# The recurrence of a hybrid decoder layer: where the state chain's step stands in each round on TensorE and VectorE

### What is the reference?

```python
    def step(state, inp):
        r_t, w_t, k_t, v_t, kk_t, a_t = inp
        sa = jnp.einsum('bhvk,bhk->bhv', state, -kk_t)
        state = (state * w_t[:, :, None, :]
                 + sa[..., None] * (kk_t * a_t)[:, :, None, :]
                 + v_t[..., None] * k_t[:, :, None, :])
        return state, jnp.einsum('bhvk,bhk->bhv', state, r_t)
    xs = tuple(jnp.moveaxis(t, 1, 0) for t in (r_h, w_h, k_h, v_h, kk, a_h))
    s0 = jnp.zeros((B, RW_HEADS, RW_HEAD_DIM, RW_HEAD_DIM), jnp.float32)
    _, ys = lax.scan(step, s0, xs)
```

### What does the change do?

On TensorE the whole front part is moved ahead of the chain's step, behind the level part. On VectorE the second half of the front part (z, the scan L, the product k2, at positions -11 to -9) is moved ahead of the chain's step, which becomes the last part of the round. The unread product that stood ahead of the chain's step at positions -11, -7, -5 and -3 is dropped, with the early take of its bank; the one in the level part stays. What is computed stays the same.

```diff
--- before.py
+++ after.py
@@ -744,10 +744,66 @@
                         for p in H:
                             ins = e.matmul(out=pT[p, s], lhsT=P[p, s], rhs=TT[p, s], start=True, stop=True)
                     ins.then_inc(*inc("rwkv_pe", ("PT", k) + u))
-            ahead = None
-            if chain is not None and front is not None and front[1] in (-11, -7, -5, -3):
-                ahead = self.take(e, R, ({-11: ("zp", 1), -7: ("tv",), -5: ("tk_",), -3: ("tb",)}[front[1]]) + (b, front[0]))
-                busy(ahead)
+            if front is not None:
+                j, o = front
+                u = (b, j)
+                g, tt, h = j // 8, (j % 8) // 2, j % 2
+                hp = 2 * g + h
+                sl = slice(tt * 512, (tt + 1) * 512)
+                if o in (-12, -11, -10):
+                    k = o + 12
+                    w3 = self.wrkv[h][:].rearrange("p (j c n) -> p j c n", j=3, c=8)
+                    if k == 0 and tt == 0:
+                        e.wait_ge(*at("wrkv", b, hp))
+                    project(w3[:, k], tt, ("zp", k) + u)
...
+                if o == -8:
+                    pt = self.take(e, R, ("kn",) + u)
+                    e.wait_ge(*at("sq", *u))
+                    e.matmul(out=pt[:, :], lhsT=bones[:], rhs=self.sq[:], start=True, stop=True).then_inc(*inc("rwkv_pe", ("kn",) + u))
+                if o == -7:
+                    e.wait_ge(*at("vb", *u))
+                    turned(self.vb, self.cen, ("tv",) + u)
+                    pt = self.take(e, R, ("bo",) + u)
+                    e.wait_ge(*at("rk", *u))
+                    e.matmul(out=pt[:, :], lhsT=bones[:], rhs=self.rk[:], start=True, stop=True).then_inc(*inc("rwkv_pe", ("bo",) + u))
+                if o == -5:
+                    e.wait_ge(*at("Kt", *u))
+                    turned(self.Kt, self.id2, ("tk_",) + u)
...
+                if o == -2:
+                    RA = self.RA[j % 5][:].rearrange("p (c n) -> p c n", c=8)
+                    pt = self.take(e, R, ("nn",) + u)
+                    for c in range(8):
+                        s = slice(c * 64, c * 64 + 64)
+                        for p in H:
+                            ins = e.matmul(out=pt[p, s], lhsT=RA[p, c, 0:64], rhs=self.Bt[p, s], start=True, stop=True)
+                    ins.then_inc(*inc("rwkv_pe", ("nn",) + u))
             if chain is not None:
                 q, c, sub = chain
                 k = (b, q, c)
@@ -789,66 +845,6 @@
                         for p in H:
                             ins = e.matmul(out=C[p, o], lhsT=self.bt[j % 5][p, s], rhs=self.U[n % 4][p, h * 64:h * 64 + 64], start=False, stop=True)
                     ins.then_inc(*inc("rwkv_pe", ("pS",) + k))
-            if front is not None:
-                j, o = front
...
-                if o in (-12, -11, -10):
-                    k = o + 12
-                    w3 = self.wrkv[h][:].rearrange("p (j c n) -> p j c n", j=3, c=8)
-                    if k == 0 and tt == 0:
-                        e.wait_ge(*at("wrkv", b, hp))
-                    project(w3[:, k], tt, ("zp", k) + u, ahead)
...
-                    turned(self.vb, self.cen, ("tv",) + u, ahead)
...
-                    turned(self.Kt, self.id2, ("tk_",) + u, ahead)
...
-                        turned(self.Bt, self.id2, ("tb",) + u, ahead)
...
-                            ins = e.matmul(out=pt[p, s], lhsT=RA[p, c, 0:64], rhs=self.Bt[p, s], start=True, stop=True)
-                    ins.then_inc(*inc("rwkv_pe", ("nn",) + u))
             if ys is not None:
                 q, c = ys
                 n = q * 8 + c
@@ -1101,6 +1097,37 @@
                 v.wait_ge(*at("PT", k, *u))
                 v.wait_ge(*at("T", k - 1, *u))
...
+            if front is not None:
+                j, o = front
+                u = (b, j)
+                hp = 2 * (j // 8) + j % 2
+                if o == -11 and j == 0:
+                    v.wait_ge(*at("sgt", b, 3))
+                    v.wait_ge(*at("SG", b, 3))
+                if o in (-11, -10, -9):
+                    k = o + 11
+                    ci = k * 4 + hp
+                    z = (self.zr, self.zk, self.zv)[k]
+                    v.wait_ge(*at("pm", k, *u))
+                    v.wait_ge(*at("pc", k, *u))
+                    if j > 0:
+                        if k == 0:
+                            v.wait_ge(*at("Rt", b, j - 1))
+                        if k == 1:
+                            v.wait_ge(*at("kk", b, j - 1))
+                            v.wait_ge(*at("sq", b, j - 1))
+                        if k == 2:
+                            v.wait_ge(*at("vb", b, j - 1))
+                    v.scalar_tensor_tensor(out=z[:], in0=R.bank(("zp", k) + u)[:, :], scalar=omm[:, ci:ci + 1], in1=self.pm[k][:, 0:512], op0=ALU.mult, op1=ALU.add).then_inc(*done(("z", k) + u, ("free", "m", ("zp", k) + u)))
+                if o == -10:
+                    v.wait_ge(*at("lw", *u))
+                    if j > 0:
+                        v.wait_ge(*at("e3", b, j - 1))
+                    v.tensor_tensor_scan(out=self.L[:], data0=self.c["scanmask"][:], data1=self.lw[:], initial=0.0, op0=ALU.mult, op1=ALU.add).then_inc(*done(("L",) + u))
+                if o == -9:
+                    v.wait_ge(*at("tk", *u))
+                    v.wait_ge(*at("z", 1, *u))
+                    v.scalar_tensor_tensor(out=self.tk[:], in0=self.tk[:], scalar=1.0, in1=self.zk[:], op0=ALU.add, op1=ALU.mult).then_inc(*done(("k2",) + u))
             if chain is not None:
                 q, c, sub = chain
                 k = (b, q, c)
@@ -1132,37 +1159,6 @@
                         v.wait_ge(*at("y", b, (n - 3) // 8, (n - 3) % 8))
                     Gb = self.GC[q % 3][:].rearrange("p (h c) -> p h c", h=2)[:, :, c:c + 1].broadcast_to([128, 2, 64])
                     v.tensor_tensor(out=self.SB[(n + 1) % 4][:].rearrange("p (h v) -> p h v", h=2), in0=self.tmp[:].rearrange("p (h v) -> p h v", h=2), in1=Gb, op=ALU.mult).then_inc(*done(("Sb",) + k))
-            if front is not None:
-                j, o = front
...
-                    v.scalar_tensor_tensor(out=self.tk[:], in0=self.tk[:], scalar=1.0, in1=self.zk[:], op0=ALU.add, op1=ALU.mult).then_inc(*done(("k2",) + u))
 
     def sp_lat(self, e, b):
         for tt in range(4):
```

More of the change, by code:

```diff
@@ L746, in pe_rwkv @@
                     ins.then_inc(*inc("rwkv_pe", ("PT", k) + u))
-            ahead = None
-            if chain is not None and front is not None and front[1] in (-11, -7, -5, -3):
-                ahead = self.take(e, R, ({-11: ("zp", 1), -7: ("tv",), -5: ("tk_",), -3: ("tb",)}[front[1]]) + (b, front[0]))
-                busy(ahead)
+            if front is not None:
[10 more added lines that the diff above has]
+                    project(w3[:, k], tt, ("zp", k) + u)
+                if h == 0 and o in (-12, -6):
+                    if j == 0 and o == -12:
+                        e.wait_ge(*at("WAt", b, 3))
+                        e.wait_ge(*at("WAa", b, 3))
+                        e.wait_ge(*at("lora"))
+                    for x in ((o + 12) // 6,):
+                        hs = slice((hp + x) * 128, (hp + x + 1) * 128)
+                        pt = self.take(e, R, ("pw", b, j + x))
+                        e.matmul(out=pt[:, :], lhsT=self.waup[0:64, hs], rhs=self.WA[0:64, sl], start=True, stop=True).then_inc(*inc("rwkv_pe", ("pw", b, j + x)))
+                        pt = self.take(e, R, ("pa", b, j + x))
+                        e.matmul(out=pt[:, :], lhsT=self.waup[64:128, hs], rhs=self.WA[64:128, sl], start=True, stop=True).then_inc(*inc("rwkv_pe", ("pa", b, j + x)))
+                if o == -8:
[11 more added lines that the diff above has]
+                    turned(self.Kt, self.id2, ("tk_",) + u)
+                if o in (-4, -3):
+                    src = (self.Kt, self.Bt)[o + 4]
+                    if o == -4:
+                        e.wait_ge(*at("A", *u))
+                    else:
+                        e.wait_ge(*at("Bt", *u))
+                        turned(self.Bt, self.id2, ("tb",) + u)
+                    RA = self.RA[j % 5][:].rearrange("p (c n) -> p c n", c=8)
+                    for half in range(2):
+                        key = (("sk", "sb")[o + 4], half) + u
+                        pt = self.take(e, R, key)
+                        for c in range(4):
+                            cc = half * 4 + c
+                            for p in H:
+                                ins = e.matmul(out=pt[p, c * 128:c * 128 + 128], lhsT=src[p, cc * 64:cc * 64 + 64], rhs=RA[p, cc, :], start=True, stop=True)
+                        ins.then_inc(*inc("rwkv_pe", key))
+                if o == -2:
+                    RA = self.RA[j % 5][:].rearrange("p (c n) -> p c n", c=8)
+                    pt = self.take(e, R, ("nn",) + u)
+                    for c in range(8):
+                        s = slice(c * 64, c * 64 + 64)
+                        for p in H:
```

(2 more changed lines are left out.)

### What does the profiler show before the change?

How to read it: one execution, slowest core, us unless ns; L and a number is a source line. 1 busy time by engine, 2 the same in 40 slices (tenths; PEclk the granted TensorE clock), 3 DMA queues, 4 the chain that set the end, 5 groups by cost and what they waited for, 6 DMA issues and landing times.

```text
span 3362.5 us, 70385 instructions; the slowest of 8 cores (3301.6 to 3362.5 us)
## 1 busy us (share of the span) xinstructions
PE 2242.4 (67%) x22765; PEld 1171.5 (35%) x23063; DVE 1647.0 (49%) x2924; ACT 1569.5 (47%) x2952; POOL 768.0 (23%) x1037
## 2 busy tenths in 40 slices
PE   3777777347888995267777743788799714888800
PEld 1444445213333442134444431333344302444400
DVE  4566566543332343455666646333234433444468
ACT  3555555135883332256556622488533302444533
POOL 1233333000001101123333310000110114454344
PEclk9798898579999998578989956999899956999955
DMA  7545322100003459452432210100235956766689
GB/s 144 65 59 77 52 47 40 29 10 9 7 3 38 55 157 93 94 87 59 68 64 45 59 26 8 13 7 5 29 38 144 120 67 227 258 243 228 219 266 312
DMA packets 179676, 299.98 MB, mean 89 GB/s; under 512 B 115555, under 2 KB 124259, under 8 KB 173184
## 3 DMA queue, kind: packets, MB, share of 16 engines
q0 software_dynamic: 129728, 172.43, 26.3%
q1 hardware_dynamic: 49600, 123.02, 15.7%
HBM read 409.85 MB, written 117.74 MB: 157 GB/s over the span
## 4 chain that ended last, share of the span: by engine, by line
PE 46%; DVE 15%; issue 13%; DMA 11%; ACT 9%; POOL 2%; POOLq 1%; DVEq 1%; another core or an unknown queue 1%; SPq 1%; ACTq 1%; PEldq 0%
PE ps L1454 7%; PE ps L679 4%; DMA g_x<-x 4%; PE ps L1378 4%; PE ps L1367 3%; PE ps L1834 3%; DMA e_W<-wbf,e_WI 2%; PE ps L1857 2%; DMA e_XA<-x1s 2%; PE ps L1538 2%; PE ps L1464 2%; PE ps L1459 2%; DMA a_x<-x 2%; PE ps L1355 1%; ACT m_PT L1389 1%
## 5 line engine op out<-in xcount | busy, mean ns | idle before, releaser
L1389 ACT ACTIVATE m_PT<-ps 128x512 bf16<-128x512 f32 (+3 forms) x640 | 290.6, 539 | 77.5 <-PE ps L1369 54.3
L1378 PE MATMUL ps<-m_PT,m_V 128*128 128x512 bf16 (+3 forms) x618 | 217.0, 354 | 64.1 <-ACT m_PT L1389 48.5
L1454 PE MATMUL ps<-p_hT,g_wg 128*128 128x512 bf16 x1000 | 234.4, 384 | 25.9 <-DMA g_wbm<-w_bml 24.3
L1367 PE MATMUL ps<-m_QT,m_KT 128*128 128x512 bf16 (+3 forms) x634 | 218.9, 353 | 9.3 <-DVE m_yml L1423 7.0
L1834 PE MATMUL ps<-e_W,e_XT 128*128 128x512 bf16 x722 | 181.7, 391 | 45.0 <-DMA e_W<-wbf,e_WI 17.0
L679 PE MATMUL ps<-p_hT,r_wrkv 128*128 128x512 bf16 x708 | 188.0, 413 | 15.3 <-issue 11.3
L1495 DVE SCALAR_TENSOR_TENSOR g_t<-g_t,ps 128x512 f32<-128x512 f32 x128 | 88.1, 688 | 218.9 <-PE ps L1459 202.4
L1482 ACT ACTIVATE g_t<-ps 128x512 f32<-128x512 f32 x128 | 76.5, 597 | 216.9 <-PE ps L1454 205.1
L1968 DVE CAST e_Y<-ps 128x512 bf16<-128x512 f32 x95 | 65.7, 692 | 186.5 <-PE ps L1857 103.9
L1867 ACT ACTIVATE e_XT<-ps 128x1024 bf16<-128x1024 bf16 x95 | 97.3, 1025 | 127.0 <-issue 59.5
L1454 PEld LDWEIGHTS ps<-p_hT,g_wg 128*128 128x128 bf16 x1024 | 101.2, 99 | 148.5 <-issue 31.0
(11 more groups left out here) (322 smaller groups left out, 5788.7 us busy)
## 6 DMA issues: line engine op xcount, KB each, us to landing
wbf<-w_all POOLq DMA_DIRECT2D x32, 1536.0 KB, 11.0
ysd<-e_Y SPq DMA_DIRECT2D x95, 256.0 KB
a_x<-x SPq DMA_DIRECT2D x32, 512.0 KB, 4.8
g_x<-x SPq DMA_DIRECT2D x32, 512.0 KB
x1s<-o_acc SPq DMA_DIRECT2D x32, 512.0 KB, 12.6
e_XA<-x1s SPq DMA_DIRECT2D x32, 512.0 KB
out<-f_OT SPq DMA_DIRECT2D x32, 512.0 KB
g_wg<-w_in POOLq DMA_DIRECT2D x32, 256.0 KB, 4.9
```

The costliest lines, as they stand in the source:

```text
L1367: ins = e.matmul(out=pt[:, c0:512], lhsT=self.KTm[h % 2][:, kb * 128:(kb + 1) * 128], rhs=self.QT[h % 2][:, qt * 512 + c0:(qt + 1) * 512], ...
L1378: e.matmul(out=po[:, c0:512], lhsT=V[:, kb, h // 2, h % 2 * 64:h % 2 * 64 + 128], rhs=self.PT[n % NPT][:, c0:512], start=kb == 0, stop=kb ...
L1389: e.activation(out=self.PT[n % NPT][:, c0:512], in_=self.R_s.bank(("s", b, n))[:, c0:512], func=AF.Exp, scale=ATT_SCALE).then_inc(*inc("at ...
L1454: ins = e.matmul(out=pt[:, :], lhsT=w[:, c, :], rhs=hTv[:, c, sl], start=c == 0, stop=c == 7)
```

### How long did it take before?

| | us |
|---|---|
| median of 3 runs (lowest, highest) | 3338.73 (3313.34, 3402.45) |
| the profiled execution | 3364.02 |
| its span on the slowest core, core 4 | 3362.5 |
| spans of the 8 cores | 3301.6 to 3362.5 |
| TensorE busy, mean granted clock of core 4 | 2242.4 (67%), 0.849 |
| VectorE busy | 1647.0 (49%) |
| ScalarE busy | 1569.5 (47%) |

### What was expected?

The prediction took the two recurrence stages as bound by what one engine waits for from another, in a fixed order of rounds. Its terms, 20 + 25 - 28 = 17 us less, took 3338.7 us to 3322 us; range 3265 to 3385 us.

### Did it help?

The edit cost 2.1% of the run time.

The changed kernel takes 3397.74 us (median of 4 runs, 3384.86 to 3410.76) beside 3335.14 us for the kernel before (median of 4 runs). The ratio is 1.021, 95% interval 1.0138 to 1.0282: slower by some 62 us, which is clear of the noise, while the interval leaves open whether it is more than 2%.

A forecast was written before the change was run, and what follows sets the result against it.

The forecast's parts named there:

- waits that the front part would fill: TensorE's waits for U ahead of pS, positions -7 and -4: 64 places at perhaps 0.4 us, about 25 us less.
- the 104 unread products: Dropped from TensorE in the recurrence stages: 44 us of work, about half, 20 us, expected back.
- 28 us on for position -9: At position -9 px comes about 1 us later in some 28 units, waiting for SB: 28 us more.
- The clock as the way to the slower side: TensorE's granted clock in the recurrence stages falls one tenth without unread products: about 3405 us; slower by over 2% 0.15.

### Why was the prediction wrong?

The forecast was 17 us faster, 3322 us; the kernel became some 62 us slower (ratio 1.021, interval 1.0138 to 1.0282).

**The main cause.** TensorE's new order. At three of twelve positions (-10, -7 and -4; at -1 TensorE's front part is empty) the chain's product pS now stands behind the front part's products and behind whatever these wait for. VectorE idles until pS is there, with pieces of the front part behind it in its line: its idle time ahead of tmp, which reads pS, went from 18.1 to 51.7 us on core 4. Shown in the length of the two recurrences (1102 us before, 1158 us with the change, mean of the 8 cores of one execution each): with the same instructions as before and only the order changed, 1153 us; with everything changed but TensorE's order, 1128 us; with TensorE's new order but pS ahead of the front part again, 1129 us, a ratio of 1.0073 (1.0038 to 1.0107), and VectorE idles 20.6 us ahead of tmp; with TensorE's part alone, the dropped products included, 1180 us and the whole slowdown, 1.0209. So of the 56 us, 30 are TensorE's order on top of the rest, all of it gone within the scatter when pS is ahead. The other 26 are the dropped products and VectorE's order.

**The step that failed: waits that the front part would fill, put down as a gain.** The sum took 25 us off because at positions -7 and -4 TensorE would have something to do while it waits for U. Two kernels that differ only in whether pS stands ahead of the front part at these two positions took 1129 and 1150 us: the term was a cost of 21 us. TensorE's wait for U did shrink about as forecast, from 69.2 to 50.1 us, and its waits for XB (27.4 to 13.9) and SB (43.1 to 65.1) with it came to 10.6 us less. But a shorter wait on TensorE was no shorter recurrence, because filling it meant that pS was issued later than it could be, in one even unit at position -10 4.05 us after the level's first waited product instead of 0.69 us, and VectorE waited instead.

**The sum term by term.** The second step that failed: the 104 unread products were to give 20 us back, half of their 44 us, and dropping them alone lengthened the recurrences by 13 us (ratio 1.0049, interval 1.0006 to 1.0091). Adding VectorE's order brought 13 us more (1128), TensorE's order everywhere but at -10, with the early take of the banks gone, another 22 us (1150), and TensorE's order at -10 the last 8 us (1158). These are differences of single executions, in this order of adding. The forecast was 20 and 25 us off and 28 us on for position -9, where px waits for SB behind the projection and the scan. That last term had about the right size: its two parts, VectorE's order and TensorE's at -10, measured 13 and 8 us. Its inside was less good. In one even unit on core 5 px came 5.79 us after the level's product P instead of 2.95 us, so 2.8 us later and not 1.2, and the projection taken at 1.67 us from a row with 7 of its 8 products takes 1.90 us.

**What was left out: the lines of the other engines.** The text followed pS to tmp and SB and to px, and stopped there. VectorE's new order, with tmp and SB behind z and the scan, also makes GpSimd's state S late, and S stands ahead of aa and tk in GpSimd's line: VectorE's k2 idles 20.7 us for them over the two sequences, where it idled for nothing of GpSimd's before. That wait is there with VectorE's order alone (20.8 us on core 4) and not with TensorE's part alone (3.1 us). With GpSimd's S moved behind aa and tk it is 0.2 us, and the recurrences are only 5 us shorter, within the scatter; the ratio of 1.0139 (1.0106 to 1.0172) overlaps with that of the change. At -4 VectorE's masks stand behind SB. That the delay spreads by these two lines is read from the traces; no run shows how many us each of them carries. The Trainium skill says the rule in "PSUM — Partial Sum Buffer", section "Engine vs sequencer instructions": the queues of ScalarE, VectorE and GpSimd are strict first in, first out, and matmuls start and complete in program order. This trace agrees: GpSimd idled 5.15 us for tmp with aa and tk behind it.

**Why dropping the unread products costs** was not separated further. The granted clock between 180 and 600 us was lower with them dropped alone, 0.83 to 0.86 by core instead of 0.87 or 0.88, and the projection at -10 in the even units from unit 4 on took 2.28 us instead of 1.90 us; that is the nearest explanation, and it is not shown.

**The clock as the way to the slower side.** It was named as the strongest one, at 3405 us, and the time came near that, but by another road, so the nearness is luck. The 3405 us are also 3339 and the clock's 66 us alone; with the 28 us for the wait at position -9, which the sentence names too, it would have been 3433 us. The clock fell by less than the tenth assumed, from 0.85 and 0.84 to 0.83 and 0.80 in the stretches of core 4. In one even unit on core 5 TensorE waited 1.97 us instead of 1.44 us ahead of the product P and ran the next projection in 3.39 us instead of 1.90 us; that stretch was granted 0.54, so mostly the level of 1.2 GHz, where the same stretch before was granted 1.00. But the clock does not follow the loss. With only the unread products dropped it is 0.84 between 180 and 600 us, as with the change, and the recurrences grew by 13 us and not by 56. With the change and pS ahead again it is 0.83, those projections are as slow as with the change (3.09 and 3.15 us at position -10 of the even units, 1.90 before), and the recurrences are 29 us shorter. With the change and the products back it is 0.87, as before, and the recurrences are 1153 us. So the 30 us of TensorE's order are not slow products as such. Where pS stands behind such a projection its slowness can count, and pS ahead of it at -10 gave 8 us back.

**What stayed open.** An attempt to place the loss at position -10 failed: with the old order there alone 1.0164 was measured and 8 us of the recurrences came back, about a quarter of what TensorE's order costs. With pS behind the front part, px and pu behind it too made the recurrences 13 us longer (1158 beside 1145; the ratios, 1.021 and 1.0114, have intervals that overlap a little), and with pS ahead they made no difference that was measurable (1129 beside 1128). Why was not traced.

### What carries over to other kernels?

A wait on the engine that one looks at is no loss by itself. Before an independent block is moved ahead of a recurrence's product to fill the wait, list what every other engine has in line behind that product's result, since all of it can move by the block's length and by the block's own waits. Put the product that most other engines wait for as early as its input allows, and fill with the parts whose results nobody has in line next; here two of the three thirds of the step could go last at no cost that was measurable (1129 beside 1128 us), and the third could not.

### What did the runs show of the hardware?

GpSimd's tk, the same tensor_scalar of 128x512 in fp32, took 1.47 us where it started while VectorE's scan was running and 0.77 us where no scan ran beside it: the median of 32 went from 1472 to 768 ns when VectorE's order put the scan earlier.

```profile
L640 POOL TENSOR_SCALAR r_tk<-r_aa,c_pv_rw,c_rwdv x32: 772/1472/1750, 101.5 to 1917.1; 128x512 f32<-128x512 f32 x32
```

```profile
L640 POOL TENSOR_SCALAR r_tk<-r_aa,c_pv_rw,c_rwdv x32: 767/768/1469, 99.0 to 1965.9; 128x512 f32<-128x512 f32 x32
```

These are the minimum, median and maximum before (core 4) and after (core 5), in ns. The scan reads two inputs from SBUF. The Trainium skill states in "SBUF — State Buffer", section "Who interferes with whom", that a VectorE instruction with two SBUF inputs contends with a GpSimd instruction that reads SBUF. The trace agrees for this pair: 0.70 us more in the one case and not in the other.

The one that started second paid. In one unit of the kernel before on core 5, tk started first, and then it took its 0.77 us and the scan, which takes 1.23 us elsewhere, took 1.47 us:

```profile
123.08 0.77 POOL L640 TENSOR_SCALAR r_tk<-r_aa,c_pv_rw,c_rwdv 128x512 f32<-128x512 f32 x1 [0.18 <-POOL r_aa L638]
123.44 1.47 DVE L1161 TENSOR_TENSOR_SCAN r_L<-c_scanmask,r_lw 128x512 f32<-128x512 f32 x1
```

VectorE's new order gave back some 0.7 us a unit on GpSimd, which its longer wait for tmp took away again (5.15 us instead of 2.12 us in one even unit on core 5).
